# One more step of filling between a chunk's transposes and its products of keys and queries, one less at eight places of the compressed attention

## The chip, the cores and the metric

The kernel runs on one core of a Trainium2 chip. The metric is the device time of one execution in microseconds (us); less is better. The core's engines are TensorE (PE in the profile; its loads of weights are PEld), VectorE (DVE), ScalarE (ACT), GpSimd (POOL) and SyncE (SP), which here only issues transfers.

## What is computed

One layer of a hybrid decoder, for a prompt of 512 tokens and 32 sampled tokens (8 sequences of 4), 544 columns in all, in 32-bit floats:

```python
h = rms_norm(x)
q, kv, gn, pr, mq, mg = split_cols(h @ w_in)        # 768, 768, 36, 2560, 512, 3072 columns
o_nsa  = native sparse attention(q, kv, gates(gn))  # compressed + selected + sliding window
o_rwkv = rwkv7(pr)                                  # a recurrence with a 64 x 64 state in each of 12 heads
o_mem  = attention of mq over 256 memory tokens
x = x + (sum over branches of sigmoid(mg) * (o_branch @ w_o)) @ w_out
x = x + (silu(hf @ w_gate) * (hf @ w_up)) @ w_down, hf = rms_norm(x);  y = rms_norm(x)
```

The compressed attention of the prompt, for each tile of 128 queries: `p = softmax(q @ kc.T)` over 31 compressed keys, masked, then `o_c = p @ vc`.

## The kernel before

Features lie on the 128 partitions, tokens along the free dimension. The recurrence is computed first, in chunks of 64 tokens: a loop over `c` from 0 to 8, where 0 to 7 are the prompt's and chunk `NCH` = 8 holds the sampled tokens. In each chunk TensorE transposes keys and their companions (`turn_bk`, line 1250), multiplies them with the queries in two halves (`grams`, line 1260), transposes the values (`turn_v`, line 1268), and solves a triangular system in five levels (`solve_first`, lines 1279 and 1280, `solve_y`, line 1288, `solve_x`, lines 1300 and 1302); the end of the chunk before (`out_w`, `out_u`, `out_s`, `out_y`) is put in between. Each of these products waits for an eviction of the last one: ScalarE's line 2170 copies the transposes of `turn_bk` out of PSUM and releases `grams`; VectorE's line 2663 masks each half of `grams` and releases the next; line 2687 copies the result of `out_w`; lines 2672 and 2675 prepare the solve.

While TensorE would wait, it does **filling**: the projections of h into query, key, value and gate columns, 40 tiles of 128 columns. A *step* is one product of 128x128 weights and 272 columns, recorded as two matmul instructions. Tiles 0 to 29 are done in 15 pairs ("units"), each in 7 phases of 4 steps (line 1166), 420 steps in all (`STEPS7`); tiles 30 to 39 are done plainly, 16 steps each, two halves of 8 (line 1191), 160 steps. How many steps are done at which place is written out by hand: `plan(key, n)` reserves the next `n` steps of the one running list for the place `key`, and `fill(key)` issues them there. The key `(c, r)` is a place in chunk c: 0 lies between `turn_bk` and the first half of `grams`, 2 ahead of `turn_v`, 3 ahead of `solve_first`, 5 + 2l and 6 + 2l ahead of `solve_x` and behind it at level l. `("cmp", t, 0)` lies between the scores of round t of the compressed attention (line 1503) and the transposes of its probabilities (line 1509), `("cmp", t, 1)` between those and the products with the values (line 1527). So a step added early shifts the tiles for all keys behind it.

The other engines follow the same list. `ended(key)` names the phases and halves that end within a key; ScalarE evicts them at that key in its own order (`evict`: line 2067 in units, 2081 for plain tiles), VectorE joins phases 3, 4 and 5 (`join_fill`: lines 2587 and 2589). GpSimd makes sums of a unit's weights (`fill_sums(u)`, lines 812 to 821), each waiting for a phase of the unit before, and in the same queue `stage(c)`, the copies of a chunk's operands (lines 864 to 866); which comes first is worked out from the plan. SyncE runs over the tiles f in order: it loads weights for tile f + 5 when tile f's are used up (line 672) and stores tile f when it is evicted (line 739 for units, 734 for plain tiles). The plain tiles go through two buffers, so the eviction of tile f waits for the store of tile f - 2, and TensorE's first half of tile f waits for the eviction of the first half of tile f - 1 (line 2081, same PSUM bank). Ahead of tile 35 SyncE does something else first:

```python
if f == N_FILL - 5:
    sp.wait_ge(consts_in, 48)
    sp.wait_ge(rows_mm, 1)
    sp.wait_ge(wkv_stored, 32)
    page_keys(0, 0, pages_of(0, 0))     # eight page numbers read, eight loads of 192 KB (line 711)
    page_keys(0, 1, pages_of(0, 1))
    window_keys(0)                      # two loads of 256 KB (line 717)
```

After the loop come the group norm of the recurrence (keys `("gn", i)`, `("gf", i)`, `("rows", 0)`), the compressed attention in four rounds (t from 0 to 3), the other attentions, the merge of the branches and the feed-forward network.

Of the kernel before, what the change touches and what calls it, by code (L numbers as in the profile page):

```python
# [267 lines left out]
def program(nc, A):  # L268
    with ExitStack() as ctx:
# [296 lines left out]
        F0, G0, STEPS7 = 2 * N_SEVEN, 7 * N_SEVEN, 28 * N_SEVEN  # L566
# [32 lines left out]
        PLAN, PLANNED = {}, [0]  # L599

        def plan(key, steps):

            PLAN[key] = (PLANNED[0], PLANNED[0] + steps)
            PLANNED[0] += steps
# [17 lines left out]
        plan(("ex", PAIRS), 10)  # L622
        N_PREP = PLANNED[0]
        for c in range(NCH):
            for r, n in {0: 1, 2: 2, 3: 3, 4: 2, 5: 1, 6: 2, 7: 1, 8: 2, 9: 1, 10: 2, 11: 1, 12: 2, 13: 1, 14: 1}.items():
                plan((c, r), n)
        for r, n in {0: 2, 2: 2, 3: 4, 4: 2, 6: 4, 12: 8, 7: 8, 8: 4, 9: 3, 10: 1}.items():
            plan((NCH, r), n)
        assert PLANNED[0] == STEPS7
        for i in range(PAIRS):  # L630
            plan(("gn", i), 4)
        for i in range(PAIRS):
            plan(("gf", i), 4)
        plan(("rows", 0), 4)
        for t in range(QT):
            plan(("cmp", t, 0), 14)
            plan(("cmp", t, 1), 13)
        assert PLANNED[0] == STEPS7 + 2 * KT * (N_FILL - F0)

        def solved(c):  # L640
# [2604 lines left out]
```

## Time and profile before

| | us |
|---|---|
| median of 3 runs (1520.44 to 1524.29) | 1520.49 |
| the profiled execution | 1521.93 |
| its span | 1520.3 |
| TensorE busy in it | 1472.1 (97%) |
| VectorE, ScalarE, GpSimd busy in it | 839.6, 406.1, 189.4 |
| the loop over the chunks, from the first products of keys and queries to those of chunk 8 | 291.9 to 542.5 |
| the four rounds of the compressed attention | 632.0 to 697.4 |

A row of the timeline gives start, duration, engine, line, operation, output and input, and a count; in brackets the idle time ahead of it and what ended that. PEclk, the granted clock of TensorE, is 9 tenths or more in all 40 slices of the page, and its mean is 0.996.

### The profile page before, as it was taken

How to read it: one execution, taken by the hardware profiler on the slowest of the kernel's cores; microseconds unless marked ns; L12 is line 12 of the kernel's file. 1: busy time of each engine (PE TensorE's matmuls, PEld its weight loads, DVE VectorE, ACT ScalarE, POOL GpSimd, SP SyncE). 2: the span in 40 equal slices, each digit the busy share in tenths (PEclk: the TensorE clock that was granted, in tenths of full speed). 3: DMA queues.
4: the chain of work that ended last, by engine and by line, in shares of the span. 5: the costliest groups of instructions: out<-in, count | busy, mean ns of one | idle time of the engine just before them, and what ended most of it. 6: DMA issues, size and time to landing. Idle time of an engine off the chain costs nothing.

```text
span 1520.3 us, 30420 instructions
## 1 busy us (share of the span) xinstructions
PE 1472.1 (97%) x12426; PEld 1145.5 (75%) x12426; DVE 839.6 (55%) x1671; ACT 406.1 (27%) x830; POOL 189.4 (12%) x256
## 2 busy tenths in 40 slices
PE   9999999999999999998999889999999999999997
PEld 8887578777767766876666767888788888888886
DVE  7654068533343345412777345777666666666664
ACT  3112362122222213213777551111311111001011
POOL 1000334422123113203100311000000000000000
PEclk9999999999999999999999999999999999999999
DMA  6222633211111227644300686332222222222221
GB/s 255 84 84 70 208 127 128 85 45 45 45 44 45 86 68 229 205 141 133 106 1 2 202 307 268 126 102 96 71 84 83 83 83 80 78 81 95 84 97 59
DMA packets 57399, 163.94 MB, mean 108 GB/s; under 512 B 7312, under 2 KB 19696, under 8 KB 55952
## 3 DMA queue, kind: packets, MB, share of 16 engines
q1 hardware_dynamic: 48608, 121.46, 24.2%
q0 software_dynamic: 7936, 39.40, 7.3%
q8 instruction: 99, 1.62, 0.4%
q10 hardware_dynamic: 720, 1.16, 0.2%
q14 instruction: 36, 0.29, 0.1%
HBM read 144.01 MB, written 22.15 MB: 109 GB/s over the span
## 4 chain that ended last, share of the span: by engine, by line
PE 91%; DVE 3%; issue 2%; DMA 1%; ACT 1%; SPq 1%; POOLq 0%; POOL 0%; DVEq 0%; ACTq 0%
PE acc L1019 25%; PE acc L1166 14%; PE acc L1902 5%; PE acc L1874 5%; PE acc L1883 5%; PE acc L1191 3%; PE acc L1927 2%; PE acc L1129 2%; PE acc L1288 2%; PE acc L1633 2%; PE acc L1114 2%; PE acc L1657 2%; PE acc L1646 2%; PE acc L1302 1%; PE acc L1546 1%
## 5 line engine op out<-in xcount | busy, mean ns | idle before, releaser
L1019 PE MATMUL acc<-sb_work,sb_ring 128*128 128x272 f32 x602 | 150.8, 392 | 0.0
L1019 PE MATMUL acc<-sb_work 128*128 128x272 f32 x530 | 133.0, 393 | 0.6 <-DVE sb_work L3046 0.6
L2384 ACT ACTIVATE sb_omemT<-acc 128x272 f32<-128x272 f32 x74 | 29.3, 396 | 386.0 <-PE acc L1874 234.5
L1019 PEld LDWEIGHTS acc<-sb_work,sb_ring 128*128 128x128 f32 x602 | 114.4, 190 | 23.6
L1019 PEld LDWEIGHTS acc<-sb_work 128*128 128x128 f32 x530 | 100.5, 190 | 22.0 <-issue 1.4
L1166 PE MATMUL acc<-sb_work,sb_ring 128*128 128x272 f32 x360 | 100.8, 408 | 0.6 <-DVE sb_work L2587 0.6
L1191 PE MATMUL acc<-sb_work,sb_ring 128*128 128x272 f32 x320 | 77.8, 395 | 2.3 <-ACT sb_work L2081 2.3
L2682 DVE TENSOR_TENSOR sb_work<-acc,sb_cst 128x384 f32<-128x384 f32 (+1 forms) x41 | 22.7, 553 | 101.0 <-PE acc L1288 101.0
L1874 PE MATMUL acc<-sb_work,sb_ring 128*128 128x272 f32 x308 | 77.2, 393 | 1.0 <-issue 1.0
L1883 PE MATMUL acc<-sb_work,sb_ring 128*128 128x272 f32 x308 | 77.1, 392 | 0.0
L1166 PEld LDWEIGHTS acc<-sb_work,sb_ring 128*128 128x128 f32 x360 | 63.6, 189 | 15.1 <-issue 2.1
L1191 PEld LDWEIGHTS acc<-sb_work,sb_ring 128*128 128x128 f32 x320 | 59.7, 190 | 17.6 <-issue 6.0
L1874 PEld LDWEIGHTS acc<-sb_work,sb_ring 128*128 128x128 f32 x308 | 58.4, 190 | 13.4 <-issue 1.4
L1883 PEld LDWEIGHTS acc<-sb_work,sb_ring 128*128 128x128 f32 x308 | 58.5, 190 | 12.1
L1019 PE MATMUL acc<-sb_onsaT,sb_work 128*128 128x272 f32 x266 | 66.6, 393 | 0.0
L1019 PE MATMUL acc<-sb_onsaT,sb_ring 128*128 128x272 f32 x266 | 66.5, 392 | 0.0
L1166 PE MATMUL acc<-sb_onsaT,sb_omemT 128*128 128x272 f32 x240 | 65.7, 406 | 0.0
L2151 ACT ACTIVATE sb_work<-acc 128x768 f32<-128x768 f32 (+3 forms) x50 | 37.2, 744 | 105.7 <-PE acc L1302 92.0
L1019 PEld LDWEIGHTS acc<-sb_onsaT,sb_ring 128*128 128x128 f32 x266 | 50.5, 190 | 10.4
L1019 PEld LDWEIGHTS acc<-sb_onsaT,sb_work 128*128 128x128 f32 x266 | 50.4, 190 | 10.6 <-issue 0.2
L2833 DVE TENSOR_REDUCE sb_small<-acc 128x2 f32<-128x256 f32 (+3 forms) x48 | 39.5, 822 | 23.2 <-PE acc L1636 22.4
L1166 PEld LDWEIGHTS acc<-sb_onsaT,sb_omemT 128*128 128x128 f32 x240 | 42.7, 189 | 10.4 <-issue 1.6
(476 smaller groups left out, 2802.3 us busy)
## 6 DMA issues: line engine op xcount, KB each, us to landing
sb_ring<-w_stream SPq DMA_DIRECT2D x144, 512.0 KB, 3.5
sb_work<-pages SPq DMA_DIRECT2D x56, 192.0 KB, 3.9
branch_gates<-sb_work SPq DMA_DIRECT2D x24, 272.0 KB, 4.6
sb_work<-branch_gates POOLq DMA_DIRECT2D x8, 816.0 KB, 14.8
sb_ring<-w_stream SPq DMA_DIRECT2D x16, 384.0 KB, 3.4
sb_work<-mem_kT SPq DMA_DIRECT2D x8, 512.0 KB, 7.9
sb_work<-mem_v SPq DMA_DIRECT2D x8, 512.0 KB, 9.2
query_features<-sb_work SPq DMA_DIRECT2D x10, 272.0 KB, 4.6
```

Source lines behind the costliest of these rows:

```text
L1019: mm = pe.matmul(out, w[:, q, :], x[q], start=q == 0, stop=q == n - 1)
L1114: mm = pe.matmul(acc[n][:, h, :], memT[:, k, n * P:(n + 1) * P], w[:, 4 * h:4 * h + 4, :].rearrange("p a c -> p (a c)"), start=k == 0, sto ...
L1129: mm = pe.matmul(acc[a][:, b, 0:HALF_T], lhsT, rhs[:, b * HALF_T:(b + 1) * HALF_T], start=True, stop=True)
L1166: mm = pe.matmul(acc[3][:, (7 * u + ph) % 2, 0:HALF_T], w, x, start=q == 0 and ph in (0, 1, 5), stop=q == 3, skip_group_check=True)
L1191: mm = pe.matmul(acc[3][:, half, 0:HALF_T], fill_at[0][:, k, :], hT[:, k, half * HALF_T:(half + 1) * HALF_T], start=k == 0, stop=k == KT - 1)
L1288: mm = pe.matmul(acc[0][rows[1 - e], s, k * C:k * C + n], gram[rows[e], par, e, i, n:2 * n], X(par, i)[rows[e], 0:n], start=True, stop=True)
L1633: pe.matmul(acc[u % 2][:, g, 0:w], qT[gs, r, t * P:w], in_all[gs, (T_SK, T_WK)[b], 0:w], start=True, stop=False)
L1874: mm = pe.matmul(bank(u, 0), w[:, 2 * q, :], x[:, x0 + 2 * q, LO], start=q == 0, stop=q == n - 1)
L1883: mm = pe.matmul(bank(u, 1), w[:, 2 * q + 1, :], x[:, x0 + 2 * q + 1, LO], start=q == 0, stop=q == n - 1)
L1902: mm = pe.matmul(bank(u, 3), s1[:, q, :], sums[:, 0, q], start=q == 0, stop=q == n - 1)
L2151: act.activation(XX[0:2 * n, c % 2, first:, :, 0:n], acc[0][0:2 * n, first:, 0:PAIRS * C].rearrange("p x (i c) -> p x i c", c=C)[:, :, :, ...
L2833: dve.tensor_reduce(small[:, c:c + 2], acc[u % 2][:, :, 0:(t + 1) * P], AX, ALU.max, negate=True)\
```

## The change

The plan gets 2 steps instead of 1 at the key `(c, 0)` of the chunks 0 to 7, and one less at each of the eight keys of the compressed attention: 13 instead of 14 at `("cmp", t, 0)`, 12 instead of 13 at `("cmp", t, 1)`. The total stays at 580. At the loop's end 428 steps are done, so the first eight plain steps (tile 30) are now issued at keys `(8, 8)` to `(8, 10)`. The assertion that the loop ends exactly at the last unit becomes "at least".

```diff
         for c in range(NCH):
-            for r, n in {0: 1, 2: 2, 3: 3, 4: 2, 5: 1, 6: 2, 7: 1, 8: 2, 9: 1, 10: 2, 11: 1, 12: 2, 13: 1, 14: 1}.items():
+            for r, n in {0: 2, 2: 2, 3: 3, 4: 2, 5: 1, 6: 2, 7: 1, 8: 2, 9: 1, 10: 2, 11: 1, 12: 2, 13: 1, 14: 1}.items():
                 plan((c, r), n)
         for r, n in {0: 2, 2: 2, 3: 4, 4: 2, 6: 4, 12: 8, 7: 8, 8: 4, 9: 3, 10: 1}.items():
             plan((NCH, r), n)
-        assert PLANNED[0] == STEPS7
+        assert PLANNED[0] >= STEPS7
         for i in range(PAIRS):
             plan(("gn", i), 4)
         for i in range(PAIRS):
             plan(("gf", i), 4)
         plan(("rows", 0), 4)
         for t in range(QT):
-            plan(("cmp", t, 0), 14)
-            plan(("cmp", t, 1), 13)
+            plan(("cmp", t, 0), 13)
+            plan(("cmp", t, 1), 12)
```

## Rows read from the trace of the kernel before

**Rows 1.** The page, the chain that ended last, by engine.
```profile
PE 91%; DVE 3%; issue 2%; DMA 1%; ACT 1%; SPq 1%; POOLq 0%; POOL 0%; DVEq 0%; ACTq 0%
```

**Rows 2.** TensorE's waits: who waited for whom, us in total, times, longest.
```profile
PE acc L1260 <- ACT sb_work L2170: 4.2, 8, 0.5
...
PE acc L1191 <- ACT sb_work L2081: 2.3, 1, 2.3
```

**Rows 3.** The timeline of TensorE, chunk 7, from the transposes on: start, duration.
```profile
507.69 0.85 PE L1250 MATMUL acc<-sb_cst,sb_work 128*128 128x128 f32 x6
508.37 0.62 PE L1166 MATMUL acc<-sb_onsaT,sb_ring 128*128 128x272 f32 x2
509.53 0.94 PE L1260 MATMUL acc<-sb_work 64*128 64x128 f32 x12 [0.53 <-ACT sb_work L2170]
```

**Rows 4.** The same of chunk 8.
```profile
540.70 0.82 PE L1250 MATMUL acc<-sb_cst,sb_work 128*64 128x128 f32 x6
541.35 1.08 PE L1166 MATMUL acc<-sb_work,sb_ring 128*128 128x272 f32 x4
542.50 0.39 PE L1260 MATMUL acc<-sb_work 64*64 64x64 f32 x6
```

**Rows 5.** The chain in order of time, a stretch of filling ahead of the loop.
```profile
230.72 12.83 PE acc L1166 x56
```

**Rows 6.** The timeline of VectorE and TensorE, compressed attention, rounds 0 and 1.
```profile
636.68 0.55 DVE L2809 TENSOR_TENSOR sb_work<-sb_work,sb_small 128x372 f32<-128x372 f32 x1
...
640.80 0.56 DVE L2813 COPY sb_work<-acc 128x384 f32<-128x384 f32 x1 [3.57 <-PE acc L1509]
...
640.27 0.49 PE L1509 MATMUL acc<-sb_cst,sb_work 128*128 128x128 f32 x3
...
646.65 0.92 PE L1527 MATMUL acc<-sb_work 64*128 64x384 f32 x4
...
649.23 6.68 PE L1191 MATMUL acc<-sb_work,sb_ring 128*128 128x272 f32 x28
```

**Rows 7.** The timeline of SyncE, ScalarE and TensorE around the store of tile 35.
```profile
639.98 0.38 SPq L734 DMA_DIRECT2D branch_gates<-sb_work  x1
...
651.33 0.33 SPq L734 DMA_DIRECT2D branch_gates<-sb_work  x1
...
671.15 0.91 SPq L734 DMA_DIRECT2D branch_gates<-sb_work  x2
...
677.17 0.69 ACT L2081 ACTIVATE sb_work<-acc 128x272 f32<-128x272 f32 x2 [9.02 <-DMA branch_gates<-sb_work]
...
677.71 2.53 PE L1191 MATMUL acc<-sb_work,sb_ring 128*128 128x272 f32 x10 [2.33 <-ACT sb_work L2081]
```

**Rows 8.** Busy time by stretch, rounds 1 and 2 of the compressed attention.
```profile
647.50:662.98 15.48, 15.48 (x90) 12.29 (x88) 3.20 (x7) 2.80 (x6) 0.00 (x0) 1.00 0.48 150
662.98:681.02 18.04, 15.71 (x89) 12.20 (x88) 3.20 (x7) 2.41 (x5) 0.00 (x0) 1.00 0.53 169
```

**Rows 9.** VectorE: the second mask in chunk 3, a join in chunk 8.
```profile
385.84 0.96 DVE L2663 TENSOR_TENSOR sb_work<-acc,sb_cst 128x768 f32<-128x768 f32 x1 [0.30 <-PE acc L1260]
...
545.14 0.43 DVE L2589 TENSOR_TENSOR sb_work<-acc,sb_omemT 128x272 f32<-128x272 f32 x1
```

**Rows 10.** GpSimd, VectorE and TensorE in chunk 4; VectorE in chunk 3.
```profile
419.09 1.27 POOL L821 TENSOR_TENSOR sb_omemT<-sb_ring,sb_omemT 128x512 f32<-128x512 f32 x1 [7.95 <-PE acc L1166]
...
419.32 2.23 DVE L2672 TENSOR_TENSOR sb_work<-sb_work,sb_cst 64x384 f32<-64x384 f32 x2
...
423.21 0.24 PE L1279 MATMUL acc<-sb_cst,sb_work 64*64 64x64 f32 x1 [0.51 <-issue]
...
386.83 1.12 DVE L2672 TENSOR_TENSOR sb_work<-sb_work,sb_cst 64x384 f32<-64x384 f32 x2
```

**Rows 11.** TensorE, the first and the last pause inside a group of products.
```profile
403.03 0.33 PE L1288 MATMUL acc<-sb_work 64*64 64x64 f32 x4 [0.91 <-issue]
...
534.45 0.33 PE L1288 MATMUL acc<-sb_work 64*64 64x64 f32 x2 [0.76 <-issue]
```

## The prediction, written before the result

> **What bounds the kernel now.** I read the chain of waits first: 91% of the span hangs on TensorE [rows 1], so a change pays only where TensorE stands idle. The view of TensorE's waits lists those places, and two of them lie in what the diff touches [rows 2]. The longest item of the whole list is line 1260, the first half of the products of keys and queries (`grams`): 4.2 us in 8 times, 0.5 us each, released by ScalarE's line 2170, which evicts the transposes ahead of it. The other is line 1191, the plain filling, which waits once for 2.3 us on ScalarE's line 2081. Then the timeline shows what surrounds the first: in chunk 7 the transposes start at 507.69, one filling step of two records follows at 508.37, and the products start at 509.53 after 0.53 us of idleness, 1.84 us after the transposes [rows 3]. The same 0.53 stands in all chunks 0 to 7. Chunk 8 already has two steps there: transposes at 540.70, four records of filling, products at 542.50, which is 1.80 us, with no idle time noted [rows 4].
>
> **Part 1, the added step.** Eight chunks get one more step at the key (c, 0). The chain shows 28 steps (56 records) of filling in 12.83 us, so a step is 0.458 us of TensorE [rows 5]. The gap is 0.53, so about 0.07 of it should remain and the step costs nothing: chunk 8 with two steps takes 1.80 from transposes to products, chunk 7 with one takes 1.84 [rows 3, 4]. The cover is the eviction of line 2170; were it gone, each step would cost its 0.458, 3.67 in all. Value taken: 0.
>
> **Part 2, the removed steps.** Eight keys of the compressed attention lose one step each: 8 x 0.458 = 3.67 us of TensorE. This pays only if the steps were not covering something that now becomes late. Ahead of the transposes of the probabilities (line 1509) VectorE ends its last scaling at 636.68 + 0.55 = 637.23, and TensorE gets there at 640.27: 3.0 us to spare, of which 0.46 goes. Ahead of the values (line 1527) VectorE's copy ends at 640.80 + 0.56 = 641.36, and TensorE gets there at 646.65: 5.3 us to spare [rows 6]. The other three rounds repeat this pattern. So the gain is the whole 3.67.
>
> **Part 3, the stall at line 1191.** The filling's total is fixed, so every filled tile from chunk 0 on is ready earlier in the plan, by 8 steps at the loop's end and from there down to none at the last key. That moves the stores on SyncE. SyncE stores tile 34 at 651.33, then reads page numbers and issues sixteen page loads and two window loads, and only at 671.15 issues the store of tile 35 [rows 7]. ScalarE cannot evict tile 37 into the same buffer before that store has landed (it starts at 677.17, released by that DMA), and TensorE, which needs the bank for tile 38, starts at 677.71 after 2.33 us of idleness [rows 7]. So 677.71 - 651.33 = 26.38 us must pass between the store of tile 34 and tile 38, and the filling now arrives after 24.05. By the old plan tile 34 ends one step into round 1 and tile 38 begins 8 steps into the second key of round 2. By the new plan tile 34 ends 7 steps into the second key of round 0, and tile 38 begins 5 steps into the second key of round 2. The 48 steps between are the same, but the values of round 0 and the scores of round 1 now lie between as well, 649.23 - 646.65 = 2.58 us [rows 6]. Besides, tile 34's store itself comes closer behind its last product: 651.33 is 1.6 us behind the end of its first step in round 1 (649.23 + 0.46), because ScalarE's exponential stands ahead of the eviction there; tile 33, which ends two steps ahead of the transposes of round 0 (640.27 - 0.92 = 639.35), is stored at 639.98, 0.6 behind [rows 6, 7]. So there will be 24.05 + 2.58 + 1.0 = 27.6 us where 26.4 are needed: the stall goes, with 1.2 us to spare. The round that holds it takes 18.04 us, the one before it 15.48, a difference of 2.56 [rows 8]; I take that. Bounds: 0 if SyncE's stretch is 3.6 us longer or the store lands as much later, 2.56 at most. What comes next on that path is tile 36's store, which follows tile 35's within half a microsecond (the row of 671.15 holds both) and is needed by the eviction of tile 38, 16 steps later; the page keys that SyncE loads in between are issued earlier than now, not later.
>
> **Part 4, what is moved along.** No instruction is added or dropped; but each of the 46 phases of filling that end in chunks 0 to 7 (counted from the plan) is evicted 1 to 8 steps earlier in the plan, on VectorE (21 phases) or ScalarE (25), and GpSimd's sums of weights and SyncE's loads and stores follow. Two places matter. In chunks 3 and 4 a join of VectorE now falls at (c, 0), in front of its second mask of `grams`. VectorE is idle there for 0.30 [rows 9] and a join takes 0.43 [rows 9], so each delays that mask by 0.13 at most, and behind it the transposes of v wait: 0 to 0.26, and I take 0.1, since TensorE has two steps to do before those. Second, GpSimd's queue: the sums of unit 12 move ahead of its staging copies for chunk 6, and the last of the four now waits for a phase that ends at (5, 2). The old plan has this pattern once, in chunk 4: the sum runs from 419.09, VectorE's two additions from 419.32 take 2.23 where an ordinary chunk takes 1.12, and TensorE's first products of the solve come 0.51 late [rows 10]. By the new plan the sums of unit 11 are done in chunk 3, so that collision leaves chunk 4 and turns up in chunk 5: -0.51 + 0.51 = 0, between -0.51 and +0.51. The Trainium skill's page "SBUF — State Buffer", section "Who interferes with whom", says that a VectorE instruction with two SBUF inputs and a GpSimd instruction that reads SBUF exclude each other, the later one standing still until the first ends. By that rule the two meet in chunk 5 as they do in chunk 4 and the sum below stands; if they passed each other there, it would be 0.5 lower, -6.6.
>
> The sum: -3.67 - 2.56 + 0.1 = -6.1 us. Against the profiled execution (1521.93, its span 1520.3) that is 1515.8; it lies 1.4 above the median of the runs, 1520.49, which therefore goes to **1514.4**.
>
> **Rivals.** (a) The stall of part 3 stays. For it: 1.2 us of margin on a stretch of 26, with sixteen page loads ahead of the store. Against it: each term is measured in this trace. -3.67 + 0.1 gives 1516.9. (b) The loop also holds four pauses in the middle of a group of products, 3.5 us in all, of which the first and the last stand in [rows 11] (0.91 and 0.76), in which the trace shows no semaphore awaited. Shifting the instructions may move them. One in each of the eight chunks would be 4 more at 0.88, +3.5: 1517.9. None at all: 1510.9. The Trainium skill's page "Runtime: NRT & Kernel Launch", section "Instruction fetch mechanics", says that instructions arrive in blocks of 16 KiB and that crossing a block is mostly hidden; if the pauses are such crossings, that rule is for the 1510.9, the rows for their staying. (c) The change does not do what it says: the added step delays the products by its full length, because the eviction's end is not what holds them. Then 3.67 comes back in the loop, and 1520.49 - 2.56 is 1517.9. Against it stands chunk 8 [rows 4]. (d) Slower: the joins on VectorE land on its chain between the masks of the solve. Each such join would cost 0.43 [rows 9]; 21 of them are 9.0 us, less 6.2 of gain: +2.8, 1523.3. It decides from 15 joins on. Against it: joins stand at neighbouring keys now, and line 2589 releases no wait of TensorE in the loop.
>
> **How the numbers follow.** Forecast 0.59, (a) 0.17, (b) with more pauses 0.08 and with none 0.06, (c) 0.06, (d) 0.04. The range from 1511.5 to 1517.9 leaves out (d), most of "none", and the forecast's outer tails. A difference of 0.3% is 4.6 us, about what a measurement of this kernel can tell from no change: below 1515.9 lie the forecast except where pauses take 1.5 us of it (0.50), "none" (0.06) and a little of (a): 0.58. Above 1525.1 lies only (d) with further pauses: 0.02. Within: 0.40.
>
> **What would show it.** Step 1: line 1260's waits fall from 0.53 to below 0.1 with 1.8 us from transposes to products as before. Step 2: rounds of the compressed attention of 14.6 us, lines 1509 and 1527 still without waits. Step 3: line 1191 without a wait, and the round of 18.04 as short as the others. Part 4: VectorE's slow pair of additions in chunk 5 instead of chunk 4. The prediction is wrong if the products of one chunk start later after those of the chunk before than they do now, or if line 1191 waits still.

## The result, and the profile after

| | before | changed |
|---|---|---|
| first set: median, us (runs; lowest to highest) | 1523.37 (10; 1516.69 to 1528.37) | 1516.78 (10; 1515.36 to 1520.03) |
| ratio to the kernel before, with 95% interval | | 0.9965 [0.9953, 0.9977] |
| second set | 1524.22 (11) | 1514.53 (6); 0.9935 [0.9922, 0.9948] |
| third set (another chip than the second) | 1523.77 (12) | 1516.41 (5); 0.9956 [0.9943, 0.9969] |
| profiled execution, its span, us | 1521.93, 1520.3 | 1518.82, 1517.2 |

The changed kernel is faster by 0.35, 0.65 and 0.44%: 5.3, 9.9 and 6.7 us by the ratios, 6.6, 9.7 and 7.4 by the medians. The forecast was -6.1 us and 1514.4. The interval of the first set reaches to both sides of the bound of 0.3% that the prediction set itself; that of the second lies beyond it, and that of the third just beyond.

Where the time went is read at a few instants, the same instruction in both profiles:

| start of | before | changed | difference | forecast |
|---|---|---|---|---|
| `grams`, chunk 0 | 291.94 | 291.85 | -0.1 | 0 |
| compressed attention, round 0 (line 1499) | 632.04 | 630.12 | -1.9 | +0.1 |
| sampled tokens (line 1546) | 698.44 | 690.30 | -8.1 | -6.1 |
| end of their stage (line 1806) | 918.24 | 915.06 | -3.2 | -6.1 |
| span | 1520.3 | 1517.2 | -3.1 | -6.1 |

Between the second and the third instant the difference is -6.2, the forecast's -3.67 - 2.56. Ahead of that the loop gave 2 us more than forecast, and behind it a stage that the diff doesn't touch gave 5 us back.

**The gap of the chunks.** The timeline of TensorE in chunk 7 of the changed kernel answers to [rows 3]:

```profile
506.20 0.84 PE L1250 MATMUL acc<-sb_cst,sb_work 128*128 128x128 f32 x6
506.88 0.62 PE L1166 MATMUL acc<-sb_work,sb_ring 128*128 128x272 f32 x2
507.34 0.62 PE L1166 MATMUL acc<-sb_onsaT,sb_omemT 128*128 128x272 f32 x2
508.04 0.94 PE L1260 MATMUL acc<-sb_work 64*128 64x128 f32 x12
```

Two steps stand where one stood, the bracket of 0.53 us is gone, and from transposes to products it is 1.84 us as before.

**The rounds and the stall.** Busy time by stretch, rounds 1 and 2, answers to [rows 8]:

```profile
644.67:659.24 14.57, 14.57 (x86) 11.54 (x84) 3.20 (x7) 2.40 (x5) 0.00 (x0) 1.00 0.45 144
659.24:673.80 14.56, 14.56 (x86) 11.53 (x84) 3.20 (x7) 2.40 (x5) 0.00 (x0) 1.00 0.58 191
```

The page's row of line 1191 (busy time and mean ns, then its idle time) answers to the second of [rows 2]:

```profile
L1191 PE MATMUL acc<-sb_work,sb_ring 128*128 128x272 f32 x320 | 78.4, 396 | 0.0
```

A round is 0.91 shorter (two steps), and the one that held the stall has the same length as its neighbour.

**The collision in GpSimd's queue**, from the timelines of GpSimd, VectorE and TensorE in chunk 5; the same three rows stood in chunk 4 in [rows 10]:

```profile
448.29 1.27 POOL L821 TENSOR_TENSOR sb_omemT<-sb_ring,sb_omemT 128x512 f32<-128x512 f32 x1 [6.45 <-PE acc L1166]
...
448.52 2.23 DVE L2672 TENSOR_TENSOR sb_work<-sb_work,sb_cst 64x384 f32<-64x384 f32 x2
...
452.41 0.24 PE L1279 MATMUL acc<-sb_cst,sb_work 64*64 64x64 f32 x1 [0.51 <-issue]
```

**Pauses, and the clock.** In the loop the timeline of TensorE now holds two long pauses inside groups; [rows 11] had the first and the last of four:

```profile
479.51 0.33 PE L1310 MATMUL acc<-sb_work 128*64 128x64 f32 x3 [0.89 <-issue]
...
545.19 0.68 PE L1335 MATMUL acc<-sb_work 64*64 64x64 f32 x15 [1.22 <-issue]
```

That is 2.1 us where it was 3.5. In the stage of the sampled tokens the changed kernel's list of TensorE's waits begins

```profile
PE acc L1742 <- issue: 5.1, 3, 2.3
PE acc L1546 <- DMA sb_work<-win_kT: 3.8, 2, 2.8
```

where the kernel before had 3.1 us at line 1742. Busy time by stretch there (the third number from the end is the granted clock):

```profile
865.00:870.00 5.00, 3.69 (x40) 3.72 (x42) 4.08 (x2) 0.85 (x1) 2.36 (x5) 0.69 1.08 332
...
900.00:905.00 5.00, 2.28 (x43) 1.89 (x41) 1.42 (x4) 3.09 (x5) 0.00 (x0) 0.94 0.54 190
905.00:910.00 5.00, 4.57 (x60) 2.70 (x64) 0.00 (x0) 0.00 (x0) 0.00 (x0) 0.50 0.02 3
```

At 0.50 TensorE runs at 1.2 of its 2.4 GHz. The stretch at 866 begins behind a wait of 2.78 us for the windows' transfer, the one at 904 during a pause of 2.29 at line 1742; a third lies at 706, behind waits of 1.69 and 0.81. The kernel before, as profiled, shows only one such stretch in this stage, at 713. The stage took 224.8 us from line 1546 to line 1806 instead of 219.8. Of the 5.0 us the pauses at line 1742 make 2.0, and the 128 products of line 1546 that start at 866.31 took 8.87 us where the other three groups took 7.21; the rest is not split up here.

### The profile page after: what moved, and what is told of

Its sections match the earlier page's. It is cut to its first block, busy times and chain, and to the rows that moved or that the text cites. A ratio compares the mean times of both kernels' runs of the same rounds, so it can differ in the third digit from the quotient of the medians.

```text
span 1517.2 us, 30420 instructions
## 1 busy us (share of the span) xinstructions
PE 1474.3 (97%) x12426; PEld 1148.7 (76%) x12426; DVE 840.4 (55%) x1671; ACT 405.5 (27%) x830; POOL 189.0 (12%) x256
## 3 DMA queue, kind: packets, MB, share of 16 engines
q8 instruction: 99, 1.62, 0.4%
## 4 chain that ended last, share of the span: by engine, by line
PE 92%; DVE 3%; issue 2%; DMA 1%; SPq 1%; ACT 1%; DVEq 0%; ACTq 0%
PE acc L1019 25%; PE acc L1166 14%; PE acc L1191 5%; PE acc L1902 5%; PE acc L1874 5%; PE acc L1883 5%; PE acc L1927 2%; PE acc L1129 2%; PE acc L1288 2%; PE acc L1633 2%; PE acc L1114 2%; PE acc L1657 2%; PE acc L1646 2%; PE acc L1302 1%; PE acc L1054 1%
## 5 line engine op out<-in xcount | busy, mean ns | idle before, releaser
L1019 PEld LDWEIGHTS acc<-sb_work,sb_ring 128*128 128x128 f32 x602 | 114.4, 190 | 23.6
```

Source lines behind the costliest of these rows:

```text
L1019: mm = pe.matmul(out, w[:, q, :], x[q], start=q == 0, stop=q == n - 1)
```

## The experiments

The kernels of one set ran on the same chip, and the kernel before beside them. Numbers 1, 2 and 4 but for (c, 3) are of one more set, on a chip where the kernel before had 1523.05 us (20 runs); numbers 3, 5, 6 are of the second set in the table above, 7 and the step at (c, 3) of the third.

**1. The loop alone.** The steps come from keys behind the loop, the compressed attention stays.

```diff
-            for r, n in {0: 1, 2: 2, ...
+            for r, n in {0: 2, 2: 2, ...
...
-                plan(("gf", i), 4)
+                plan(("gf", i), 2 if i < 4 else 4)
```

> The kernel before with the added step at (c, 0) in the eight chunks, but the compressed attention left as it was; the eight steps are taken from the four keys ("gf", 0) to ("gf", 3), which lie behind the loop and ahead of the compressed attention. My theory: the gap of 0.53 us ahead of line 1260 is filled at no cost, so 8 x 0.458 = 3.67 us less in all, shown at the start of the gate scores or of the compressed attention; the rounds of the compressed attention stay at 15.5 us, and line 1191 keeps its wait of 2.3 us, because the plan is the old one from there on: about -3.7 us against the kernel before. Rival 1, the gain comes from the shorter rounds alone: the loop would be longer by 3.67 us, and the whole unchanged, 0. Rival 2, the difference is set by pauses and by the granted clock in stretches that the change doesn't touch: no fixed relation, anything from -7 to +2.

1520.11 us, ratio 0.9981 [0.9969, 0.9993]: -2.9. In its profile round 0 starts at 628.63, 3.4 earlier than before. Busy time of rounds 1 and 2, then the row of TensorE's waits:

```profile
644.09:659.57 15.48, 15.48 (x89) 12.29 (x88) 3.20 (x7) 2.80 (x6) 0.00 (x0) 1.00 0.46 145
659.57:676.98 17.41, 15.72 (x90) 12.21 (x88) 3.20 (x7) 2.41 (x5) 0.00 (x0) 1.00 0.53 179
```
```profile
PE acc L1191 <- ACT sb_work L2081: 1.7, 1, 1.7
```

The steps are free in the loop, and the stall stays with the old plan. Rival 1 falls.

**2. The stall alone.** The plan is the old one; SyncE stores tile 35 ahead of the second half of the loads.

```diff
                     page_keys(0, 0, pages_of(0, 0))
+                if f == N_FILL - 4:
                     page_keys(0, 1, pages_of(0, 1))
                     window_keys(0)
```

> The kernel before with its plan unchanged; only SyncE's queue differs: of the page and window loads that stand together ahead of the store of tile 35, the eight of page_keys(0, 1) and the two of window_keys(0) stand ahead of the store of tile 36 instead. My theory, that the 2.3 us at line 1191 are the eviction of tile 37 held up by the late store of tile 35: SyncE's stretch ahead of that store is halved, some 9 us shorter, the wait of line 1191 is gone, and the third round of the compressed attention falls from 18.0 to 15.5 us: -2.6 us. The loop is untouched, line 1260 keeps its 4.2 us. Rival: the wait moves one tile on, since tile 36's store now comes late in the place of tile 35's and the eviction of tile 38 waits: between 0 and -2.6. Rival 2, the store is not the cause: 0, the wait stays.

1521.10 us, ratio 0.9987 [0.9976, 0.9999]: -2.0. Rounds 1 and 2:

```profile
646.57:662.05 15.48, 15.48 (x89) 12.30 (x87) 3.20 (x7) 2.81 (x6) 0.00 (x0) 1.00 0.49 145
662.05:677.54 15.49, 15.49 (x90) 12.29 (x88) 3.20 (x7) 2.52 (x5) 0.00 (x0) 1.00 0.66 201
```

18.04 has become 15.49, and line 1191 has no wait left in the list: the late store was the cause, and nothing took its place at tile 38. With -2.9 of the loop these make -4.9, where the whole change gave -5.3 to -9.9 in the three other sets.

**3. The same split on the changed kernel.**

> The changed kernel with SyncE's queue split as in the run that moved the eight page loads and two window loads from ahead of tile 35's store to ahead of tile 36's. My theory: the wait of line 1191 is gone in the changed kernel already, with 1.2 us to spare, so the split finds nothing: 0 against the changed kernel, within 1. Rival: the stores still delay something that shows elsewhere than at line 1191: -1 to -2.6.

1516.25 us, ratio 0.9943 [0.9928, 0.9958], against 0.9935 of the changed kernel in that set: no gain, as the stall is gone already. That it went by the margin that the prediction worked out can be read in the changed kernel. SyncE's timeline has the store of tile 34, ScalarE's the eviction that waits for the store of tile 35, TensorE's the run of filling in which tile 38 begins after five steps:

```profile
642.06 0.37 SPq L734 DMA_DIRECT2D branch_gates<-sb_work  x1
...
667.98 0.40 ACT L2081 ACTIVATE sb_work<-acc 128x272 f32<-128x272 f32 x1 [4.94 <-DMA branch_gates<-sb_work]
...
667.35 5.67 PE L1191 MATMUL acc<-sb_work,sb_ring 128*128 128x272 f32 x24
```

TensorE needs the bank at 667.35 + 5 x 0.458 = 669.64, which is 27.6 us behind the store of tile 34, as forecast. The eviction ends at 668.38: 1.3 us to spare, where 1.2 were forecast.

**4. The step at other places.** Three kernels move the eight steps, or add eight more:

```diff
 changed:         {0: 2, 2: 2, 3: 3, ...
 at (c, 2):       {0: 1, 2: 3, 3: 3, ...
 at (c, 3):       {0: 1, 2: 2, 3: 4, ...
 a third (c, 0):  {0: 3, 2: 2, 3: 3, ...     and ("cmp", t, ...) 12 and 11
```

> The changed kernel with the added step of chunks 0 to 7 at (c, 2), ahead of the transposes of v, instead of (c, 0); the compressed attention as in the changed kernel. My theory: the gap of 0.53 us ahead of line 1260 is back eight times and the added step is paid in full, so the loop is 8 x 0.458 = 3.67 us longer than in the changed kernel; the wait at line 1191 stays away, since the stores' order is nearly that of the changed kernel: +3.7 us against the changed kernel, -2.6 against the kernel before. Rival 1, where in the loop the step stands doesn't matter: as fast as the changed kernel. A third way: (c, 2) has a wait of its own that a further step covers; then less than 3.7 is lost, at least 0.

> The changed kernel with the added step of chunks 0 to 7 at (c, 3), ahead of the first products of the solve, instead of (c, 0). The run with the step at (c, 2) had shown that TensorE waited there too, some 0.2 us for VectorE's second mask, though no idle time is listed. At (c, 3) TensorE comes some 0.5 us after the last release (VectorE's line 2675 ends at 358.80 in the profile of the changed kernel's predecessor, the products of line 1279 start at 359.29), so nothing is waited for. Theory: the whole step is paid, 8 x 0.458 = 3.7 us more than the changed kernel, with the 0.53 us ahead of line 1260 back. Rival, the place in the loop doesn't matter: as fast as the changed kernel.

> The changed kernel with three steps at (c, 0) instead of two, and one more taken from each of the eight keys of the compressed attention (12 and 11). My theory: the gap of 0.53 us is used up by the added step of the change; of the next one only what is left, about 0.07, is hidden, so the loop is 8 x (0.458 - 0.07) = 3.1 us longer and the compressed attention 3.67 shorter: -0.5 us against the changed kernel, if the values' products (line 1527) still have cover. Rival, the delay of line 1260 isn't what matters and any step put there is free: -3.7 against the changed kernel. Rival 2, the rounds of the compressed attention run out of cover: +1 to +3.

The price of a place is read in the timelines from the transposes of chunk 2 to those of chunk 3. The changed kernel, the step at (c, 2), at (c, 3), and the third step, in this order:

```profile
349.49 0.84 PE L1250 MATMUL acc<-sb_cst,sb_work 128*128 128x128 f32 x6
...
380.33 0.85 PE L1250 MATMUL acc<-sb_cst,sb_work 128*128 128x128 f32 x6
```
```profile
348.82 0.84 PE L1250 MATMUL acc<-sb_cst,sb_work 128*128 128x128 f32 x6
...
379.89 0.85 PE L1250 MATMUL acc<-sb_cst,sb_work 128*128 128x128 f32 x6
```
```profile
349.30 0.84 PE L1250 MATMUL acc<-sb_cst,sb_work 128*128 128x128 f32 x6
...
380.60 0.85 PE L1250 MATMUL acc<-sb_cst,sb_work 128*128 128x128 f32 x6
```
```profile
350.02 0.85 PE L1250 MATMUL acc<-sb_cst,sb_work 128*128 128x128 f32 x6
...
381.18 0.85 PE L1250 MATMUL acc<-sb_cst,sb_work 128*128 128x128 f32 x6
```

From one transpose to the next the lengths are 30.84, 31.07, 31.30 and 31.16 us; the kernel before, with a step less, has 380.44 - 349.59 = 30.85. So in this chunk the added step costs 0 at (c, 0), 0.23 at (c, 2), 0.46, which is the whole step, at (c, 3), and 0.32 as a third at (c, 0), where 0.39 was expected. At (c, 3) the whole kernel takes 1519.41 us, ratio 0.9974 [0.9963, 0.9985], which is 3.0 more than the changed kernel beside it (3.7 expected). With the third step it takes 1517.54, ratio 0.9961 [0.9946, 0.9976], about the changed kernel's 0.9965. At (c, 2) it takes 1515.42, ratio 0.9950 [0.9937, 0.9962], where 3.7 us more than the changed kernel were expected: that expectation fell, and its third way, a wait at (c, 2) that the step covers, fits the lengths above. (The changed kernel has no runs in the set of this one and of the third step; its ratios in the others are 0.9965, 0.9935 and 0.9956.) The timeline of this kernel and of the changed one shows the cover, at the second half of `grams`, the filling and the transposes of v; of the changed kernel VectorE's second mask stands last:

```profile
353.23 0.94 PE L1260 MATMUL acc<-sb_work 64*128 64x128 f32 x12
354.10 1.64 PE L1166 MATMUL acc<-sb_work,sb_ring 128*128 128x272 f32 x6
355.58 0.82 PE L1268 MATMUL acc<-sb_cst,sb_work 128*128 128x128 f32 x6
```
```profile
353.90 0.94 PE L1260 MATMUL acc<-sb_work 64*128 64x128 f32 x12
354.76 1.19 PE L1166 MATMUL acc<-sb_work,sb_ring 128*128 128x272 f32 x4
355.99 0.85 PE L1268 MATMUL acc<-sb_cst,sb_work 128*128 128x128 f32 x6
...
354.88 0.96 DVE L2663 TENSOR_TENSOR sb_work<-acc,sb_cst 128x768 f32<-128x768 f32 x1 [0.30 <-PE acc L1260]
```

Three steps take 1.48 us there and two take 1.23, not 0.92: the transposes of v wait some 0.2 to 0.3 us for VectorE's second mask, which ends at 355.84, 0.15 ahead of them, and no bracket says so. The rest of the expected loss, 8 x 0.23 = 1.8 us, is less than what executions of one kernel differ by; the times do not show it.

**5. The pauses.** 64 more matmul instructions at the very start move all that follow on TensorE by as many; their result is read by nobody.

```diff
-            keep_clock(20)
+            for _ in range(52):
+                pe.matmul(acc[0][:, 0, 0:40], ones_h, ones_h[:, 0:40], start=True, stop=True)
```

> The changed kernel with 52 products of 40 columns in place of 20 of 128 columns at line 1011, the ones at the very start that nobody reads: 104 recorded matmul instructions instead of 40, which shifts every later instruction of TensorE by 64 records. Theory: the pauses inside groups are the arrival of the next 16 KB of TensorE's instructions; between the first two pauses at line 1742 lie 127 records, so a packet holds 128 with their weight loads. Every pause then comes 64 records earlier in its stretch: at line 1742 the first with some 82 records of its run still to come instead of 18, the second with 125 of 128 instead of 61; in the loop the pauses turn up at other products, and their sum may change by some 2 us either way. The time stays within 2 us of the changed kernel. Rival: the pauses hang on what is computed or transferred there, and stay where they are (18 and 61).

The time was expected within 2 us of the changed kernel, and it is 18.7 us behind (1533.23, ratio 1.0056 [1.0042, 1.0069]). Narrow as they are, the added products take longer than those that they replace: the ones behind them start at 23.6 us instead of 8.5, which is 15 of the 18.7. So the time is no measure here. The place of the pauses is. The changed kernel's timeline at line 1742 first, then that of the shifted one (its lines are one further on):

```profile
890.77 1.19 PE L1742 MATMUL acc<-sb_ring,sb_work 128*32 128x64 f32 x67
893.81 1.09 PE L1742 MATMUL acc<-sb_ring,sb_work 128*32 128x64 f32 x61 [1.84 <-issue]
```
```profile
913.07 1.99 PE L1743 MATMUL acc<-sb_ring,sb_work 128*32 128x64 f32 x128
915.00 0.29 PE L1743 MATMUL acc<-sb_work 32*32 32x64 f32 x3
917.28 0.42 PE L1743 MATMUL acc<-sb_work 32*32 32x64 f32 x13 [1.99 <-issue]
```

The pause came after 67 of the 128 records. Shifted by 64, the boundary should lie after 3 and, 128 further, after 131. The pause is at 131 (the 128 and three of the next run); at 3, and at the first place, there is none. So the expected 82 and 125 were boundaries without a pause, and the count fits at one place only; numbers 6 and 7 give two more. Why one boundary shows and another does not stays open. In the changed kernel the transfers' view has one instruction packet in the half microsecond from 891.00, just ahead of the pause of 1.84 (from 891.97), and one in that from 903.00, in which the pause of 2.29 begins (903.14):

```profile
q8 instruction: 1, 0.02, 13.2%
...
q8 instruction: 1, 0.02, 12.6%
```

**6. The clock held.** 19 products that nobody reads, where TensorE waits in the stage of the sampled tokens, in the changed kernel:

```diff
+            def keep_clock_at(n):
+                for _ in range(n):
+                    pe.matmul(acc[2][0:HD, 0, 2 * P:3 * P], ident[:, 0:HD], ident, start=True, stop=True)
             def compress(p):
+                if p >= 2:
+                    pe.wait_ge(sb_done, p)
+                    keep_clock_at(4 * p - 5)
...                                             # att_scores: three ahead of the third
             pe.wait_ge(sb_done, 1)
+            keep_clock_at(6)
             pe.wait_ge(ss_dve, 1)
```

> The changed kernel with 19 further products of 128 columns whose result nobody reads, in four places of the sampled-token stage where TensorE waits: six ahead of the first scores of the attention (a wait of 1.5 to 1.7 us there), three ahead of the third (0.8), three and seven ahead of line 1546 of the third and fourth pair (waits of 0.8 to 1.9 and 1.6 to 4.5). Theory: the stretches at half clock near 706 and 866 us began behind these waits, so with the waits filled the granted clock stays at full there, and each stretch of 3.4 us that goes saves up to 1.7 us: -1 to -3 us against the changed kernel, and a smaller spread of the executions. Rival 1: the clock falls without regard to these waits: 0, or up to +1 where the products outlast the waits. Rival 2: the half clock falls into time that waits for transfers anyway: no gain though the stretches go.

1514.93 us, ratio 0.9938 [0.9923, 0.9953], against 1514.53 and 0.9935. Busy time by stretch, this kernel and the changed one:

```profile
704.00:711.00 7.00, 6.62 (x54) 4.22 (x51) 5.26 (x17) 4.51 (x17) 3.87 (x7) 1.00 0.41 120
866.00:871.00 5.00, 4.27 (x78) 4.30 (x80) 3.20 (x2) 1.73 (x3) 2.42 (x5) 1.00 1.08 344
```
```profile
704.00:711.00 7.00, 6.14 (x36) 3.04 (x36) 4.56 (x16) 3.89 (x17) 3.90 (x7) 0.76 0.48 139
866.00:871.00 5.00, 4.69 (x56) 4.72 (x58) 3.08 (x2) 1.85 (x3) 2.57 (x6) 0.66 1.08 343
```

The half clock is gone, from the whole stage in fact, and its profile has the stage at 219.6 us; but the times show no gain, where 1 to 3 us were expected. The runs on record bear on this, as each lists its mean granted clock: over the 130 executions that do, one whose clock is 0.001 below the mean of its kernel's runs in the same set took on average 0.8 us more. By an estimate from that, the mean clock of 0.9982 here, against 0.9960 of the changed kernel beside it, would be worth 1.7 us. It was not seen; that the added products cost as much is possible and not shown. The 19 products are 38 records, and the pause at line 1742 moved by 38, from 61 records to come to 99:

```profile
891.98 1.64 PE L1752 MATMUL acc<-sb_ring,sb_work 128*32 128x64 f32 x99 [1.40 <-issue]
```

**7. Earlier page loads.**

```diff
-            late_values(0)
-            sp.wait_ge(ss_mm, 4)
-            page_keys(3, 0, ids_last[0])
+            sp.wait_ge(ss_mm, 3)
+            page_keys(3, 0, ids_last[0], range(NPG // 2))
+            sp.wait_ge(sw_mm, 2)
             window_keys(3)
+            sp.wait_ge(ss_mm, 4)
+            page_keys(3, 0, ids_last[0], range(NPG // 2, NPG))
+            late_values(0)
             late_values(1)
```

> The changed kernel with SyncE's loads for the fourth pair of sampled sequences put ahead of the sixteen late loads of values: the first four pages as soon as the second pair's first scores are done, the window when its window scores are done, the other pages after its last scores. Theory: line 1546 of the fourth pair, which waits 2.6 to 4.5 us for these loads in every profile so far, finds them landed, some 5 us earlier than now: -2.5 to -4.5 us against the changed kernel, and the half-clock stretch that began behind that wait near 866 us goes, up to 1.7 us more. Rival 1: the values' loads, now 5 us later, are waited for instead at line 1742: 0. Rival 2: the time goes into longer pauses of the instruction stream at line 1742: -1.

> The same with, besides, nine products of 128 columns that nobody reads where TensorE waits ahead of the first (six) and third (three) scores of the attention. Theory: the half-clock stretch near 706 us goes as well; in the run with 19 such products that brought nothing that the times could tell, so here too 0 to -1.5 us against the run with the early loads alone. The pauses at line 1742 come 18 records earlier in their runs (79 still to come where there were 61). Rival: the products outlast the waits, +0.5.

(`page_keys` takes the pages to load as a further argument; the nine products are those of number 6 ahead of the first and the third scores.) Alone 1515.59 us, ratio 0.9948 [0.9935, 0.9960]; with nine products 1513.06, ratio 0.9928 [0.9916, 0.9941]; the changed kernel beside them had 0.9956. The first expectation fell: 0.8 us below the changed kernel where 2.5 to 4.5 were expected. The second was exceeded, 2.5 us where 0 to 1.5 were expected. Two timelines of the kernel with both edits, GpSimd's and TensorE's, show what the loads still wait for:

```profile
860.63 0.54 POOL L946 DMA_DIRECT2D sb_work<-pages  x1 [0.60 <-issue]
...
866.96 8.87 PE L1553 MATMUL acc<-sb_work 128*64 128x128 f32 x128 [2.99 <-DMA sb_work<-pages]
```

SyncE has issued its last load for this pair at 853.4, but GpSimd, which loads the other sequence's eight pages, issues its last at 860.63; such a load lands some 5.9 us later, at 866.5. The list of waits had named the later of two transfers that come almost together. In the profile of the first kernel the wait for these pages is 1.0 us and the granted clock from 866 to 871 us is 1.00, but two pauses of 0.64 and 1.57 us stand inside the products of this line; in that of the second the granted clock there is 0.66 as before. In the second the pause at line 1742 comes with 79 records to come, as expected with 18 records more ahead of it. With both edits the kernel is 3.3 us faster than the changed one and 10.7 faster than the one before, the fastest of all; of which edit that is, five executions of each can't say.

**8. The changed kernel again**, in the second and the third set.

> The changed kernel as it is, once more, as the measure for the others of this set. Theory: -6.1 us against the kernel before, of which the loop and the compressed attention show 8 us in the profile (the start of line 1546) whenever the pauses of the loop fall as in its first profile; behind that point the stage of the sampled tokens takes between 225 and 232 us from execution to execution, by pauses at line 1742 and by stretches in which TensorE is granted half its clock, and that sets the spread of some 5 to 10 us between executions. Rival: the change itself lengthens that stage, because the transfers it waits for now come later relative to it; then this profile shows a stage of 230 or more once more, and the gain stays at 4 to 5 us.

> The changed kernel once more, as the measure for the others of this set, and to settle how large its gain is, which was 5.3 us in one set and 9.9 in another. Theory: the loop and the compressed attention give 8 us, as in both profiles of it, and the stage of the sampled tokens makes the difference from execution to execution; the mean over three sets should lie near 7 to 8. Rival: the first set is typical, 5 us.

(From line 1546 to line 1806, as counted here, the kernels measured until then take 218.2 to 224.8 us; the 225 to 232 of the first expectation seem to be counted to a later point.) Line 1546 starts at 689.70 and 690.76 in these two profiles, and its stage takes 223.6 and 221.6 us; that of the split loads on the old plan took 218.2. Three profiles of the changed kernel, 221.6 to 224.8, against three with the old plan behind the loop, 219.8, 218.2 and 221.7, speak a little for the rival, a stage made longer by the change; so do the three further ones with the changed plan there, 219.8 with the step at (c, 2), 221.3 at (c, 3) and 222.1 with the split. The medians speak against it: by them the changed kernel gained 6.6, 9.7 and 7.4 us, 7.9 in the mean (7.3 by the ratios), which leaves less than 1 us of the 8.2 by which line 1546 starts earlier in the mean of its three profiles. A share of 1 us stays open. The first two profiled executions of the changed kernel also lay 2.0 and 2.6 us above the median of its runs, and that of the kernel before 1.4 below.

## Why the prediction was right or wrong

**Part 1, the added step: right**, and by its own reason. The eviction of line 2170 is the cover: 1.84 us from transposes to products with one step and with two, a third step costs 0.32 of its 0.46, and the step costs all of 0.46 at (c, 3). Rival (c) falls. The sign that the prediction set against itself, products of a chunk that start later after those of the chunk before, did turn up twice, and not by the step: in chunk 7 (32.01 us instead of 31.22) through the pause of 0.89 at 479.51, and in chunk 1 (28.63 instead of 28.51), where the kernel with the step at (c, 3) has 28.62 with one step at that place.

**Part 2, the removed steps: right.** -0.91 per round, and lines 1509 and 1527 wait for nothing.

**Part 3, the stall: right in size and cause.** It goes with the new plan (27.6 us from the store to tile 38, margin 1.3 where 1.2 was forecast), and with the old plan when the store alone is moved. Rival (a) falls.

**Part 4, what moves along: right on the collision**, which left chunk 4 for chunk 5 with the same 2.23 and 0.51 us. In the timelines GpSimd's sum runs from 448.29 to 449.56, so 1.0 us of it falls behind the start of VectorE's pair at 448.52, and the pair takes 1.1 us longer than elsewhere. The Trainium skill's page "SBUF — State Buffer", section "Who interferes with whom", has the two engines lock each other out of shared ports; the trace agrees, 2.23 us for two additions that take 1.12 elsewhere. The 0.1 for the joins of chunks 3 and 4 did not come: the join runs from 385.34 in chunk 3, and the second mask starts 0.86 us behind the start of line 2687's copy (384.87, 385.73) as before (384.98, 385.84). Rival (d) falls: both chunks with a join in that place became shorter (30.95 and 30.85 us from products to products, where they were 32.49 and 31.43), and the two that became longer are those named under part 1.

**Rival (b), wrongly put aside.** It was given 0.06 for fewer pauses. They did move with the shift of the instructions, and in the loop from 3.5 to 2.1 us; that is 1.4 of the 2.0 us by which the loop was faster than forecast. The remaining 0.6 has no row of its own. How much of this the shift makes is not shown: the kernel with the split loads has the old loop, and in its profile the pauses at the places of the old ones make 2.7 us and round 0 starts at 631.11, 0.9 earlier than in the kernel before.

**The step that failed is the last of the sum**: "it lies 1.4 above the median of the runs, 1520.49, which therefore goes to 1514.4". The 1520.49 was the median of three runs. The 53 of all sets have medians from 1523.05 to 1524.22, single runs from 1516.69 to 1528.37. From 1523.37 the forecast's -6.1 comes to 1517.3, and 1516.78 was measured. So the difference was right to within what the sets differ by, and the level, 2.9 us too low, is more than the whole error of the time (2.4). That the time still fell into the range is luck: it lies beside the 1516.9 of rival (a), a stall that stays, and line 1191 has no wait. The same step set the chances: 0.58 for more than 0.3% took a difference of 6.1 as if two medians could place it to better than the 1.5 us between it and the bound; the three sets gave 5.3, 9.9 and 6.7.

**What had no term at all** is the stage of the sampled tokens. Its code is the same in the kernel before, the changed one and those of numbers 1 to 4, and it takes from 218.2 to 224.8 us in their profiles, with pauses at line 1742 (2.3 to 5.1 us) and stretches at half clock. In the profiled execution it gave back 5 of the 8.1 us, and the loop's -1.9 stood where the sum had +0.1: two terms taken as nothing or nearly so, which partly cancel. The prediction followed the edit as far as line 1546 and let everything behind it shift through unchanged.

## What to carry to other kernels

Fill a gap with work whose length is known from the same trace, and take it from a place whose next wait has slack: here both sides of such a move were priced to a tenth of a microsecond per chunk. A change of 0.4% needs a level from as many runs as the spread asks for, so look first at how far runs of the unchanged kernel lie apart, and at which stage makes that. A list of waits names the last to arrive: before moving one transfer, look for a second one right behind it.

## What the runs showed of the hardware

The pauses inside groups of small products go with the arrival of TensorE's instructions. They move record for record with the instructions ahead of them (67 of 128 before, 131 with 64 more; 61 to come, then 99 with 38 more and 79 with 18 more), two of them stand 127 recorded matmuls apart, and the three of the changed kernel at line 1742 each have a packet in the instruction queue within 1.6 us ahead of their start or at it. The page counts 99 such packets with 1.62 MB, 16.4 KB each; TensorE's 12426 recorded matmuls are 97 times 128:

```profile
q8 instruction: 99, 1.62, 0.4%
```

The Trainium skill's page "Runtime: NRT & Kernel Launch", section "Instruction fetch mechanics", has the blocks of 16 KiB and calls their crossing mostly hidden. The trace agrees on the size, and on most crossings, as the 99 packets stand beside five such pauses in the loop and at line 1742; at line 1742, in runs of 64-column products of which 128 take 2 us, a pause took 0.2 to 2.3 us. Products of 128 columns are not free of them, as number 7 shows. Of this the shift with the instructions is shown, and that the wait is for the packet is read from the two standing together.

TensorE's wait can hide in busy rows: ahead of the transposes of v some 0.2 to 0.3 us were waited for in chunk 2, and the list of waits had nothing there; two steps showed 1.19 us instead of 1.08. What a place covers is read better from the distance of two instants than from the idle times.
